# A weight stream in transfers of 1 MB in place of 2 MB

## The edit

Each of the 71 loads ahead of the tail becomes two transfers over half the columns each (1 MB with rows of 8 KB; 0.5 MB for load 0). The first half raises a semaphore of its own, `first_landed`, and is issued when the whole of the load two before has landed; the second half is issued when the first half of the load before has landed. TensorE waits for both halves. The order of the bytes, their places and the tail stay.

```diff
--- before.py
+++ after.py
@@ -333,6 +333,7 @@
             return slice(h * HALF // 2, (h + 1) * HALF // 2)
 
         w_landed = [sem(f"w_landed{i}") for i in range(LANDINGS)]
+        first_landed = [sem(f"first_landed{i}") for i in range(LANDINGS)]
         x_landed, par_landed, rows_landed = sem("x_landed"), sem("par_landed"), sem("rows_landed")
         hist_c_landed = sem("hist_c_landed")
         history_placed = sem("history_placed")
@@ -412,14 +413,18 @@
                 if i != SPARE_LOAD and unit + n > RING:
                     sp.wait_ge(w_used, used_for(unit + n - 1 - RING))
 
-            def landed(i):
-                sp.wait_ge(w_landed[i % LANDINGS], 16 * (i // LANDINGS + 1))
+            def landed(i, half=1):
+                sp.wait_ge((first_landed, w_landed)[half][i % LANDINGS], 16 * (i // LANDINGS + 1))
 
             for i in range(TAIL):
                 room(i)
+                middle = (LOAD_AT[i] + LOAD_AT[i + 1]) // 2
                 if i >= FLIGHT:
                     landed(i - FLIGHT)
-                fetch(LOAD_AT[i], LOAD_AT[i + 1]).then_inc(w_landed[i % LANDINGS], 16)
+                fetch(LOAD_AT[i], middle).then_inc(first_landed[i % LANDINGS], 16)
+                if i >= FLIGHT - 1:
+                    landed(i - FLIGHT + 1, 0)
+                fetch(middle, LOAD_AT[i + 1]).then_inc(w_landed[i % LANDINGS], 16)
             for part in range(len(TAIL_AT) - 1):
                 lo = TAIL_AT[part]
                 if lo in LOAD_AT:
@@ -660,6 +665,7 @@
 
                 for i in loads_begun_by(c):
                     if i < TAIL:
+                        pe.wait_ge(first_landed[i % LANDINGS], 16 * (i // LANDINGS + 1))
                         pe.wait_ge(w_landed[i % LANDINGS], 16 * (i // LANDINGS + 1))
 
             def tile(c, t):
```

## The computation

```python
for l in range(DEPTH):                       # DEPTH = 2
    x = x + 0.5 * swiglu(rmsnorm(x, norm_g[l, 0]), ffn_w_in[l, 0], ffn_w_out[l, 0])
    h = rmsnorm(x, norm_g[l, 1])
    if l % 2 == 0:
        ...
        m, ha, hb = conv_heads_mixer(h, ...)  # causal convolutions of width 31 and 3, two projections
    else:
        ...
        m, hp = pool_mixer(h, ...)            # causal means over 2, 4, 8 and 16 positions
    x = x + m
    x = x + 0.5 * swiglu(rmsnorm(x, norm_g[l, 2]), ffn_w_in[l, 1], ffn_w_out[l, 1])
y = rmsnorm(x, final_norm_g)

def swiglu(h, w_in, w_out):
    gate, up = jnp.split(h @ w_in, 2, axis=-1)
    return (jax.nn.silu(gate) * up) @ w_out
```

## Baseline

| what | before |
|---|---|
| time, median of 3 runs | 467.5 us (467.12 to 468.34) |
| time of the profiled execution | 467.49 us |
| its span, slowest core (1) | 465.6 us |
| spans of the 8 cores | 462.8 to 465.6 us |
| HBM read, each core | 154.85 MB |
| mean rate over the span | 334 GB/s |
| TensorE busy | 368.5 us (79%) |

### One profiled run, no edit

One profiled execution on the slowest core, in us unless ns is written; L12 is line 12 of the kernel. 1 busy time (PEld: TensorE's weight loads), 2 busy tenths in 40 slices (PEclk: granted clock), 3 DMA queues, 4 the chain that ended last, 5 costly groups with the idle time before them and its releaser, 6 DMA issues.

```text
span 465.6 us, 5978 instructions; the slowest of 8 cores (462.8 to 465.6 us)
## 1 busy us (share of the span) xinstructions
PE 368.5 (79%) x2346; PEld 185.2 (40%) x2346; DVE 62.1 (13%) x199; ACT 68.5 (15%) x187; POOL 15.1 (3%) x26
## 2 busy tenths in 40 slices
PE   0998989999996789988867787666867698666685
PEld 0932325899992343323222222222222432223344
DVE  0300101110158930000000100000000310000000
ACT  1200001200185351111110010000200121010200
POOL 1000000000024400000000000000000000000000
PEclk9999999999997899998998798999998799989999
DMA  7999999999999999999999999999999999999995
GB/s 220 324 342 342 341 345 338 346 341 348 341 345 340 348 336 335 350 343 336 352 342 343 342 350 343 338 350 343 349 346 345 341 343 345 345 334 343 341 330 188
DMA packets 13251, 156.13 MB, mean 335 GB/s; under 512 B 1516, under 2 KB 2668, under 8 KB 3880
## 3 DMA queue, kind: packets, MB, share of 16 engines
q1 hardware_dynamic: 12528, 154.65, 96.8%
q10 hardware_dynamic: 696, 1.11, 0.7%
HBM read 154.85 MB, written 0.91 MB: 334 GB/s over the span
## 4 chain that ended last, share of the span: by engine, by line
DMA 98%; issue 1%; PE 0%; SPq 0%; ACT 0%; DVE 0%; ACTq 0%; DVEq 0%
DMA w_sb<-stream 98%; PE psum L923 0%; SPq L407 0%; SPq L416 0%; ACT w_sb L652 0%; ACT x_room_sb L647 0%; PE psum L934 0%; ACT rms_sb L594 0%; DVE r_sb L1141 0%; SPq L430 0%; DVEq L1140 0%; ACTq L651 0%; ACTq L593 0%; ACTq L646 0%
## 5 line engine op out<-in xcount | busy, mean ns | idle before, releaser
L763 PE MATMUL psum<-w_sb,norm_room_sb 128*64 128x512 f32 (+2 forms) x640 | 143.6, 595 | 39.3 <-DMA w_sb<-stream 33.8
L763 PEld LDWEIGHTS psum<-w_sb,norm_room_sb 128*64 128x64 f32 x640 | 49.3, 146 | 124.6 <-issue 119.8
L763 PE MATMUL psum<-w_sb,hidden_room_sb 128*64 128x512 f32 x176 | 44.5, 645 | 17.8 <-DMA w_sb<-stream 17.7
L708 PE MATMUL psum<-w_sb,norm_room_sb 128*32 128x512 f32 (+1 forms) x576 | 53.5, 522 | 4.3 <-DMA w_sb<-stream 4.2
L735 PE MATMUL psum<-hidden_room_sb,w_sb 128*128 128x96 f32 x352 | 39.7, 275 | 0.0
L735 PEld LDWEIGHTS psum<-hidden_room_sb,w_sb 128*128 128x128 f32 x352 | 39.5, 192 | 0.4 <-issue 0.4
L708 PEld LDWEIGHTS psum<-w_sb,norm_room_sb 128*32 128x32 f32 x576 | 19.8, 110 | 36.6 <-issue 33.5
L763 PEld LDWEIGHTS psum<-w_sb,hidden_room_sb 128*64 128x64 f32 x176 | 14.1, 146 | 45.5 <-issue 45.5
L923 PE MATMUL psum<-w_sb,hidden_room_sb 128*64 128x128 f32 (+2 forms) x182 | 22.6, 378 | 6.5 <-DMA w_sb<-stream 6.5
L1158 DVE SCALAR_TENSOR_TENSOR w_sb<-psum,r_sb,norm_room_sb 128x512 f32<-128x512 f32 (+1 forms) x9 | 6.4, 707 | 156.0 <-PE psum L763 100.5
L683 PE MATMUL psum<-x_room_sb,w_sb 128*128 128x96 f32 x96 | 13.1, 300 | 11.3 <-DVE x_room_sb L983 11.3
(11 more groups left out here) (111 smaller groups left out, 141.6 us busy)
## 6 DMA issues: line engine op xcount, KB each, us to landing
w_sb<-stream SPq DMA_DIRECT2D x70, 2048.0 KB, 12.2
w_sb<-stream SPq DMA_DIRECT2D x3, 1024.0 KB, 9.1
w_sb<-stream SPq DMA_DIRECT2D x2, 768.0 KB, 8.6
w_sb<-stream SPq DMA_DIRECT2D x2, 512.0 KB, 8.8
w_sb<-stream SPq DMA_DIRECT2D x2, 384.0 KB, 8.7
w_sb<-stream SPq DMA_DIRECT2D x4, 128.0 KB, 7.5
x_gains_sb<-x_gains ACTq DMA_DIRECT2D x1, 404.0 KB, 9.7
w_sb<-stream SPq DMA_DIRECT2D x1, 256.0 KB, 7.4
```

Source lines behind the costliest of these rows:

```text
L708: mm = pe.matmul(psum[s * GROUP:(s + 1) * GROUP, EARLY_BANK[t] + g, 0:2 * width], xn[:, k, g * GROUP:(g + 1) * GROUP], weights(c, at + 2 * ...
L763: mm = pe.matmul(psum[half_rows(h), b, 0:rhs[h].shape[-1]], lhs[h], rhs[h], start=start, stop=stop)
```

## Timing with the edit

The kernel now needs 1.5% more time.

The changed kernel takes 474.55 us (median of 5 runs, 474.21 to 474.89) and the kernel before, run beside it, 467.16 us (467.03 to 468.34): a ratio of 1.0148, 95% interval 1.0133 to 1.0164. That is 7.4 us slower. All eight cores are slower alike: their spans go from 462.8 to 465.6 us before to 470.5 to 472.9 us after.

The account below looks back on a forecast made before the run. The prediction took the weight stream's DMA rate to bound the kernel. It added 6.5 us, a third of a possible 19.5 us from slower 8 KB rows, to 467.5 us: 474.0 us, range 465.5 to 486.0.

Parts of the forecast that it names:

- the rate of the stream alone sets the end: Whole kernel: bound by the weight stream, 98% DMA; landing in 1 MB steps spares only TensorE waits off the path.
- the queues don't run dry with 3 MB at most in flight: Halved loads: 2 MB stay queued at each issue, though the most queued falls from 4 to 3 MB; no cost.
- transfers of 1 MB with 8 KB rows move less, as at the end of the kernel before: Halved loads: 330 GB/s as in the tail's 442 to 448 us, not 345; 147.8 MB would cost 19.5 us more.
- a third of 19.5 us is likeliest, 6.5 us: Halved loads: likeliest cost is a third of the full slowdown read from the tail, giving 474.0 us.
- the phase: Tail: part of its rate drop may belong to the last phase on all eight cores, not row size; no separate size.
- The other side: Halved stream: smaller steps hold engines closer, rate rises 1%, end about 463.5 us; faster by over 0.3% given 0.16.

## Review

### Why the prediction was right in its time, and what it misread

**The main cause.** The same bytes come in packets of half the size, twice as many, and the DMA engines, busy all the time, move fewer bytes in a busy microsecond: 338 in place of 343 GB/s over 147.8 MB of loads. Of the 7.5 us that the cores' spans grew by on average, 6.6 are data packets that took longer in sum. Rows of 8 KB alone, with the transfers, landings and issue rule of before, took 473.59 us beside 471.21 us (1.0052); the whole change took 475.94 us on that chip (1.0105) and 474.55 against 467.16 us in the first comparison (1.0148). Short rows are the largest part that could be singled out, and half of the whole on the chip where both were measured; the other half is not fully explained (below).

**That the rate of the stream alone sets the end: right.** The chain that ended last is 98% DMA before and after. TensorE waited 62 us for the stream before in its three largest such waits (51.5, 6.5 and 4.2 us) and 64 us after (52.2, 5.8 and 5.7 us), so the finer landings gave it nothing either, as it waited for both halves.

**That the queues don't run dry with 3 MB at most in flight: right.** The DMA share stays at 99 to 100%, and the change with up to 4 MB in flight, as before, took 1.0107 of the kernel before against 1.0105 with 3 MB.

**That transfers of 1 MB with 8 KB rows move less, as at the end of the kernel before: right in direction, read from the wrong stretch.** The prediction took the two 1 MB pieces with 8 KB rows to fill 442 to 448 us, where the rate was 330 GB/s against 345 before it, 4.4% less. The sizes of single packets in that trace say otherwise: on this core the 8 KB rows begin at 438 us, and from 444.4 us on rows of 6 and 4 KB take their place, at 324 GB/s in 445 to 448 us. So about half of the bytes in the stretch that was used came in rows shorter than those of the 70 changed loads of 2 MB. A stretch of the kernel before with 8 KB rows all but alone is this one:

```profile
439.00:444.00 5.00, 3.33 (x22) 1.50 (x20) 0.00 (x0) 0.11 (x1) 0.00 (x0) 1.00 0.99 339
```

From 345 to 339 GB/s is 1.7%, over 147.8 MB some 7.5 us, with no discount at all; the eight cores have 333 to 343 there, 338 in the mean, which is the changed kernel's rate. It is a thin sample all the same: the 8 KB packets of that tail took 379 ns on average, two of them 758 ns and so no more than one of 16 KB. And a stretch of 6 us scatters by more than the 1.5% in question: in 442 to 448 us, where the changed kernel has 8 KB rows alone, its cores moved 307 to 335 GB/s in the first comparison and 333 to 347 in a second execution on another chip.

**That a third of 19.5 us is likeliest, 6.5 us: right in size, by luck.** Measured were 7.4 us. The third was a discount for a thin sample and for the phase, not a measurement, and it happened to bring the cost close to what was measured. A second basis for the price lay in the records of single packets of the trace before: the shortest take 611 ns for 16 KB and 309 ns for 8 KB, 7 ns more for two halves. Over the 9,088 additional packets and 16 engines this is an estimate of 4.0 us, and 71 more completions on every engine, each a 4-byte packet of 9 ns, add 0.6 us: 4.6 us, from the records alone. It is not a law either. On another chip rows alone cost 2.4 us and the completions with the issue rule 0.8 us, and with rows of 4 KB the same estimate gives 14.0 us where 34.4 were measured.

**The other side, a more even share of memory that makes the stream 1% faster, did not come.** Two packets of 8 KB take 771.0 ns on average where one of 16 KB took 760.4.

**What holds the engines below their own pace.** At 611 ns for 16 KB, 16 engines would move 429 GB/s; they move 343 with all cores running, as the mean packet takes 760 ns. Only 42% of the 16 KB packets are within 2% of the shortest; that the others wait for something outside of the engine is argued, not shown. The Trainium skill, HBM Reference, section Specifications (TRN2), gives 716 GB/s for a memory that two cores share, about 358 GB/s for each; the trace's 343 lies just under it, and no run here had one core of a pair alone. Where memory sets the pace, a fixed cost in the engine can be partly hidden behind it. That fits the chip whose kernel before was already slower (471.2 us, 768 ns a packet), where the change cost 4.7 and not 7.4 us; it is argued and not shown.

**What stays open.** On the chip with all parts, 0.52% by rows and 0.12% by transfers leave 0.41% of 1.05%. Joining both parts in another way, with each row in two 8 KB packets that an engine takes one after the other and transfers by even and odd partitions, took 1.0098 of the kernel before on another chip, more than the sum of 1.0064, which speaks for an interaction; the chips differ too much among themselves to call it shown. The runs with short rows alone also had the pieces of a row apart in HBM, every other 8 or 4 KB, so their price may be in part one of place and not of length; no run separates the two.

### What to carry to other kernels

In a kernel that is bound by DMA with busy engines, cut loads finer only if something waits for their landing, and then keep the rows long: rows of 8 KB in place of 16 cost 0.5% alone and rows of 4 KB 7.3%, at the same bytes and transfers (their pieces lay apart in HBM), while twice the transfers at the same row size cost 0.1%. A load can be halved by even and odd partitions with its rows whole, at 472 us here, but not by lower and upper partitions, at 696 us or more. And before the price of a shape is read from a stretch of a trace, look at the sizes of the packets in it: here the stretch that was used held shorter rows too, and gave 4.4% where the change slowed the stream by some 1.5%. A stretch of 6 us is too short for an effect of that size.

### What the runs showed of the hardware

Loads of partitions 0 to 63 and 64 to 127 in turn ran at 221 to 239 GB/s and took 696 us or more, with a median packet at twice the shortest duration (1,201 against 611 ns); even and odd partitions in turn, with as many bytes and transfers, ran at 338 to 341 GB/s and took 472 us. All engines are busy in both. That the way into SBUF is what narrowed is argued and not shown.
The fixed cost of a packet is small here: durations of the shortest are 46, 84, 159, 309 and 611 ns for 1, 2, 4, 8 and 16 KB, some 8 ns and then 37.7 ns for each KB. Yet rows of 4 KB lost 34.4 us where that cost explains 14.0.

The same kernel before took 467.2 us in the first comparison and 468.9 and 471.2 us on two chips later, and the change cost 7.4 us where it was fastest and 4.7 us where it was slowest, within 1.4 us of the same time after (474.55 and 475.94 us).
